# Residual and output transfers in four parts, layer norms over five steps of the down products

## What was changed

The residual loads and the stores of the layer norms' results go in four parts of two blocks (0.5 MB) each, every part with a semaphore of its own. A store part leaves after every second `lno` step. A load part waits for the store part of the same blocks only, and VectorE waits for a load part at every second product. In the first two groups of tiles the 18 steps of a tile's layer norm are spread over five list entries of the next tile's down products in place of eight. The final waits of both queues cover all four parts.

```diff
--- before.py
+++ after.py
@@ -255,7 +255,7 @@
             main = down_steps(("1", t))
             if t > 3 * p:
                 main.insert(1, ("st", ("1", t - 1), 7))
-            seq += spread(main, ln_steps(("1", t - 1)) if t > 3 * p else [], 1, 8)
+            seq += spread(main, ln_steps(("1", t - 1)) if t > 3 * p else [], 1, 5)
     for t in range(NT):
         prior = ("1", 5) if t == 0 else ("2", t - 1)
         main = [("glu", t, 0), ("st", prior, 7)]
...
@@ -314,7 +314,8 @@
     names = ("grp aev dev stat ybf ysq mean msq var std rstd sub mul lno lnf qadd kadd scb kzb st sz sbf bn ve mvs rs nmr gate mrg "
              "init cva un").split()
     sems = {n: Sem("s_" + n) for n in names}
-    dmas = {n: Sem("d_" + n) for n in (["cv", "mask", "bv", "uz", "hb", "hx", "la", "ls", "sa", "ss", "xt", "x2", "xc", "cst"]
+    dmas = {n: Sem("d_" + n) for n in (["cv", "mask", "bv", "uz", "hb", "hx", "xt", "x2", "xc", "cst"]
+            + [n + str(j) for n in ("la", "ls", "sa", "ss") for j in range(4)]
             + ["xb%d" % i for i in range(3)] + ["w%d" % i for i in range(NS1)] + ["f%d" % i for i in range(NS1)] + ["b%d" % i for i in range(NS1)]
             + ["c%d" % i for i in range(NCS)] + ["us%d" % i for i in range(NSH)] + ["sh%d" % i for i in range(NSH)]
             + ["cw"])}
...
@@ -814,7 +816,8 @@
 
                 def conv(t, cc):
                     if cc == 0:
-                        e.wait_ge(d_sa.s, d_sa[("1", 4) if t == 0 else ln_of(JOB[t - 1])])
+                        for j in range(4):
+                            e.wait_ge(d_sa[j].s, d_sa[j][("1", 4) if t == 0 else ln_of(JOB[t - 1])])
                     name = ("cv", t, cc)
                     evac(name, acc[:, cc, :], bank(name), AF.Identity, bias=cvc("conv_b", cc), scale=0.5)
                     e.wait_ge(s_aev.s, s_aev[name])
...
@@ -935,8 +938,8 @@
                     R = ffn_resid(f)
                     if oc == 0 and f == ("2", 7):
                         e.wait_ge(s_lnf.s, s_lnf[("2", 7), 7])
-                    elif oc == 0:
-                        by = d_la if R is acc else d_ls
+                    elif oc % 2 == 0 and f != ("2", 7):
+                        by = (d_la if R is acc else d_ls)[oc // 2]
                         e.wait_ge(by.s, by[f])
                     e.wait_ge(s_grp.s, s_grp[name])
                     if f[0] == "1":
...
@@ -1066,8 +1069,8 @@
 
                 def wo(t, oc):
                     name = ("wo", t, oc)
-                    if oc == 0:
-                        e.wait_ge(d_ls.s, d_ls["h", t])
+                    if oc % 2 == 0:
+                        e.wait_ge(d_ls[oc // 2].s, d_ls[oc // 2]["h", t])
                     e.wait_ge(s_grp.s, s_grp[name])
                     done(e.scalar_tensor_tensor(out=res[:, oc, :], in0=bank(name), scalar=0.5, in1=res[:, oc, :],
                                                 op0=ALU.mult, op1=ALU.add), name)
...
@@ -1162,10 +1165,11 @@
                         g, b = ("A_g1", "A_b1") if kind == "1" else ("A_g2", "A_b2")
                     s_lnf.up(e.tensor_scalar(out=R[:, kc, :], in0=R[:, kc, :], scalar1=cvc(g, kc), scalar2=cvc(b, kc),
                                              op0=ALU.mult, op1=ALU.add), (ln, kc))
-                    if kc == 7 and ln != ("2", 7):
-                        e.wait_ge(s_lnf.s, s_lnf[ln, 7])
+                    if kc % 2 and ln != ("2", 7):
+                        e.wait_ge(s_lnf.s, s_lnf[ln, kc])
                         to = {"1": hr, "2": hr2, "3": outT}[kind]
-                        (d_sa if R is acc else d_ss).up(e.dma_start(out=to[t], in_=R[:]), ln, 16)
+                        (d_sa if R is acc else d_ss)[kc // 2].up(
+                            e.dma_start(out=to[t, :, kc - 1:kc + 1, :], in_=R[:, kc - 1:kc + 1, :]), ln, 16)
 
                 d_xb[0].up(e.dma_start(out=xb[0][:], in_=xT[0]), 0, 16)
                 load_f1(0)
...
@@ -1281,8 +1286,14 @@
                         d_sh[n % NSH].up(e.dma_start(out=sh[32 * s:32 * s + 32, n % NSH, :].rearrange("c (g w) -> c g w", w=SHW),
                                                      in_=src), (n, s), 16)
 
-                def load_resid(by, to, src, key):
-                    by.up(e.dma_start(out=to[:], in_=src), key, 16)
+                def load_resid(by, to, src, key, free=None, kept=None):
+
+                    for j in range(4):
+                        if free is not None:
+                            e.wait_ge(free[0][j].s, free[0][j][free[1]])
+                        if kept is not None:
+                            e.wait_ge(kept[0][j].s, kept[0][j][kept[1]])
+                        by[j].up(e.dma_start(out=to[:, 2 * j:2 * j + 2, :], in_=src[:, 2 * j:2 * j + 2, :]), key, 16)
 
                 def load_job(t):
 
...
@@ -1311,19 +1322,15 @@
                             e.wait_ge(s_grp.s, s_grp["g", f, fc])
                             load_resid(*((d_la, acc) if f[1] == 0 else (d_ls, res)), xT[f[1]], f)
                         if f == ("2", 6) and fc == 4:
-                            e.wait_ge(d_sa.s, d_sa["3", 5])
-                            e.wait_ge(d_ss.s, d_ss["2", 6])
-                            load_resid(d_la, acc, hr2[6], f)
+                            load_resid(d_la, acc, hr2[6], f, (d_sa, ("3", 5)), (d_ss, ("2", 6)))
                     elif kind == "dn":
                         f, oc = a
                         if f[0] == "1" and 1 <= f[1] <= 4 and oc == 7:
                             t = f[1] + 1
                             if t % 2 == 0:
-                                e.wait_ge(d_sa.s, d_sa["1", t - 2])
-                                load_resid(d_la, acc, xT[t], ("1", t))
+                                load_resid(d_la, acc, xT[t], ("1", t), (d_sa, ("1", t - 2)))
                             else:
-                                e.wait_ge(d_ss.s, d_ss["1", t - 2])
-                                load_resid(d_ls, res, xT[t], ("1", t))
+                                load_resid(d_ls, res, xT[t], ("1", t), (d_ss, ("1", t - 2)))
                         if f == ("1", 3) and oc == 0:
                             e.wait_ge(s_grp.s, s_grp["u", ("1", 5), NFC - 1])
                             e.wait_ge(d_hb.s, d_hb["1", 0])
...
@@ -1345,13 +1352,10 @@
                             if f[0] == "1":
                                 load_resid(d_la, acc, xT[f[1]], f)
                             else:
-                                e.wait_ge(d_ss.s, d_ss["2", f[1]])
-                                load_resid(d_la, acc, hr2[f[1]], f)
+                                load_resid(d_la, acc, hr2[f[1]], f, None, (d_ss, ("2", f[1])))
                         if h == 6:
-                            e.wait_ge(d_ss.s, d_ss[("1", 5) if t == 0 else ("2", t - 1)])
                             by = d_sa if t % 2 == 0 or t > 5 else d_ss
-                            e.wait_ge(by.s, by["1", t])
-                            load_resid(d_ls, res, hr[t], ("h", t))
+                            load_resid(d_ls, res, hr[t], ("h", t), (d_ss, ("1", 5) if t == 0 else ("2", t - 1)), (by, ("1", t)))
                         if h == 7 and t + 1 < NT:
                             e.wait_ge(s_dev.s, s_dev["k", t, 7])
                             d_cst.up(e.dma_start(out=cst[:], in_=csd[t + 1]), t + 1, 16)
...
```

More of the change, by code:

```diff
@@ L428, in _emit @@
          s_scb, s_kzb, s_st, s_sz, s_sbf, s_bn, s_ve, s_mvs, s_rs, s_nmr, s_gate, s_mrg, s_init, s_cva, s_un) = sems.values()
-        d_cv, d_mask, d_bv, d_uz, d_hb, d_hx, d_la, d_ls, d_sa, d_ss, d_xt, d_x2, d_xc, d_cst = (
-            dmas[n] for n in ("cv", "mask", "bv", "uz", "hb", "hx", "la", "ls", "sa", "ss", "xt", "x2", "xc", "cst"))
+        d_cv, d_mask, d_bv, d_uz, d_hb, d_hx, d_xt, d_x2, d_xc, d_cst = (
+            dmas[n] for n in ("cv", "mask", "bv", "uz", "hb", "hx", "xt", "x2", "xc", "cst"))
+        d_la, d_ls, d_sa, d_ss = ([dmas[n + str(j)] for j in range(4)] for n in ("la", "ls", "sa", "ss"))
         d_xb = [dmas["xb%d" % i] for i in range(3)]
@@ L1233, in _ @@
                 assert k == len(CAST_ORDER), k
-                e.wait_ge(d_sa.s, d_sa.n)
-                e.wait_ge(d_ss.s, d_ss.n)
+                for j in range(4):
+                    e.wait_ge(d_sa[j].s, d_sa[j].n)
+                    e.wait_ge(d_ss[j].s, d_ss[j].n)
             @block.sync
```

## The program it belongs to

```python
def layer_norm(x, g, b):
    mu = jnp.mean(x, axis=-1, keepdims=True)
    var = jnp.mean(jnp.square(x - mu), axis=-1, keepdims=True)
    return (x - mu) * lax.rsqrt(var + LN_EPS) * g + b

def swiglu_ffn(h, w_gate, w_up, w_down):          # D_FF = 2816
    return (jax.nn.silu(h @ w_gate) * (h @ w_up)) @ w_down

x = layer_norm(alpha * x + 0.5 * swiglu_ffn(x, wg1, wu1, wd1), ln1_g, ln1_b)
m = hybrid_mixer(x, ...)   # q,k,v,g,glu_a,glu_b,gate_r,gate_c = x @ w_in + b_in;
                           # retention in chunks of 128, causal convolution of width 31 with its own layer norm,
                           # gated sum of both, @ w_out
x = layer_norm(alpha * x + m, ln2_g, ln2_b)
x = layer_norm(alpha * x + 0.5 * swiglu_ffn(x, wg2, wu2, wd2), ln3_g, ln3_b)
```

## Where the time went without the edit

| what | value |
|---|---|
| median of 3 runs | 4017.6 us |
| lowest and highest | 4014.93 and 4629.42 us |
| the profiled execution's own time | 4018.19 us |
| its span on the slowest core | 4016.6 us |
| spans of the 8 cores | 4000.8 to 4016.6 us |
| granted TensorE clock, mean of a core | 0.985 to 0.987 |
| TensorE busy | 3855.8 us, 96% |
| VectorE busy | 1711.4 us, 43% |
| ScalarE busy | 1252.3 us, 31% |
| GpSimd busy | 641.3 us, 16% |
| chain that ended last | PE 85%, DMA 6%, DVE 3%, issue 2% |

### One profiled run, no edit

The page is one execution under the profiler, slowest core; times in us unless marked ns, Lnnn a source line. Parts: engine busy times, 40 slices in busy tenths (PEclk is TensorE's granted clock), DMA queues, the critical chain, the costliest instruction groups (busy, mean ns, idle before and its releaser), DMA issues.

```text
span 4016.6 us, 62698 instructions; the slowest of 8 cores (4000.8 to 4016.6 us)
## 1 busy us (share of the span) xinstructions
PE 3855.8 (96%) x21248; PEld 1863.5 (46%) x21248; DVE 1711.4 (43%) x2784; ACT 1252.3 (31%) x1980; POOL 641.3 (16%) x626
## 2 busy tenths in 40 slices
PE   7998999879998999999999999999999999999995
PEld 3443444335444544554455455445544544554442
DVE  1124313436344544543554445445435644553332
ACT  1112212233233433332442343243324323432211
POOL 1002101112121112112110211121122112111100
PEclk9998999989999999999999999999999999999998
DMA  9688845797889858456735755574567457554552
GB/s 190 136 140 194 186 99 116 190 211 188 197 234 205 201 186 247 135 178 209 202 125 176 230 176 170 188 228 128 175 210 197 153 177 219 160 175 164 189 177 70
DMA packets 198178, 716.05 MB, mean 178 GB/s; under 512 B 22560, under 2 KB 63904, under 8 KB 185376
## 3 DMA queue, kind: packets, MB, share of 16 engines
q1 hardware_dynamic: 183120, 572.50, 47.2%
q0 software_dynamic: 12448, 122.76, 15.9%
q10 hardware_dynamic: 2304, 16.78, 1.2%
HBM read 695.64 MB, written 139.53 MB: 208 GB/s over the span
## 4 chain that ended last, share of the span: by engine, by line
PE 85%; DMA 6%; DVE 3%; issue 2%; SPq 1%; POOL 1%; ACT 1%; DVEq 0%; POOLq 0%; ACTq 0%
PE ps L517 58%; PE ps L548 12%; PE ps L609 5%; PE ps L583 3%; DMA U<-xT 2%; DMA udram<-U 1%; PE ps L560 1%; PE ps L562 1%; PE ps L610 1%; SPq L1281 1%; DMA hr<-U 1%; DVE U L973 1%; DMA U<-wbf 1%; DMA U<-udram 1%; PE ps L660 1%
## 5 line engine op out<-in xcount | busy, mean ns | idle before, releaser
L517 PE MATMUL ps<-U 128*128 128x512 bf16 x11648 | 2584.0, 380 | 28.3 <-DMA U<-wall 16.5
L517 PEld LDWEIGHTS ps<-U 128*128 128x128 bf16 x11648 | 1133.5, 98 | 1363.3 <-issue 45.7
L548 PE MATMUL ps<-U 128*128 128x512 bf16 x2816 | 633.5, 381 | 8.7 <-DMA U<-wbf 6.3
L746 ACT ACTIVATE U<-ps,cv 128x512 f32<-128x512 f32 (+1 forms) x576 | 391.2, 688 | 778.2 <-PE ps L517 339.1
L928 DVE SCALAR_TENSOR_TENSOR U<-sgt,ps 128x512 bf16<-128x512 f32 x352 | 241.6, 686 | 861.8 <-PE ps L517 821.8
L548 PEld LDWEIGHTS ps<-U 128*128 128x128 bf16 x2816 | 275.4, 98 | 337.0 <-issue 17.6
L746 ACT ACTIVATE sgt<-ps 128x512 f32<-128x512 f32 x352 | 210.4, 598 | 698.0 <-PE ps L517 697.7
L753 ACT ACTIVATE ysq<-U 128x512 bf16<-128x512 f32 x256 | 161.2, 630 | 782.6 <-DVE U L943 289.5
L1137 POOL TENSOR_TENSOR U<-U 128x512 bf16<-128x512 f32 x128 | 179.9, 1406 | 1190.7 <-DVE U L1002 1190.5
L1163 POOL TENSOR_SCALAR U<-U,cv 128x512 f32<-128x512 f32 x192 | 201.9, 1060 | 596.9 <-ACT U L800 372.3
L609 PE MATMUL ps<-U 128*128 128x256 bf16 x2048 | 267.5, 274 | 0.6 <-ACT U L746 0.6
(11 more groups left out here) (74 smaller groups left out, 2156.9 us busy)
## 6 DMA issues: line engine op xcount, KB each, us to landing
U<-wbf SPq DMA_DIRECT2D x811, 512.0 KB, 4.4
wbf<-wall POOLq DMA_DIRECT2D x89, 512.0 KB, 9.1
U<-udram SPq DMA_DIRECT2D x256, 135.0 KB, 5.1
hr<-U POOLq DMA_DIRECT2D x15, 2048.0 KB, 12.5
U<-hr SPq DMA_DIRECT2D x15, 2048.0 KB, 9.6
U<-wall POOLq DMA_DIRECT2D x33, 512.0 KB, 16.7
wbf<-U SPq DMA_DIRECT2D x33, 512.0 KB, 18.9
U<-xT SPq DMA_DIRECT2D x8, 2048.0 KB, 16.8
```

The costliest lines, as they stand in the source:

```text
L517: inst = e.matmul(ps[:, b, :], lhsT=w[:, k, :], rhs=src[:, k, :], start=(k == 0), stop=(k == n - 1))
L548: mm = e.matmul(ps[:, b, :], lhsT=ring[:, slot_of[g], r * P:(r + 1) * P], rhs=act[:, fc, :], start=(fc == 0), stop=(fc == NFC - 1))
L746: s_aev.up(e.activation(out=out, in_=in_, func=func, **kw), name)
```

## Expected

The kernel was taken as bound by TensorE, busy 96% of the span, so only its idle time could be won. 4017.6 less 40 (waits) and 8 (end) plus 4 given back made about 3974 us, range 3960 to 3994.

## Measured

New time over old: 0.9969, so close to no change.

The changed kernel took 4004.33 us (median of 13 runs) against 4016.8 us before (13 runs on the same chip). The ratio is 0.9969, 95% interval 0.9959 to 0.9979: 12 us faster where 43.6 us were forecast. In some executions all cores of a die ran at a lower granted clock; the two medians count them, and every ratio, run and comparison told here leaves them out.

A forecast was written before the change was run, and what follows sets the result against it.

The forecast's parts named there:

- two residual waits that vanish: TensorE's statistics matmul L560 waits behind VectorE's variance, 35.8 us in two pieces; both vanish, 40 us with clock, statistics and issue.
- 8 us from the end: Kernel's end: the last store, started 17.4 us before the close, shrinks to 0.5 MB with three more issues ahead; 8 us.
- 4 us given back: Five-step norms delay product evacuations and squares a little, and the DMA-crowded slice of 800 to 900 us comes sooner; 4 us lost.
- a quarter of each duration: First phase, third tile's residual: a quarter stored and a quarter loaded cost 5.1 + 3.6 us, against 20.35 and 14.49 whole.
- The rest of the kernel hides its residual transfers: Outside the two residual waits and the end, cutting the transfers gains nothing.
- The wait for the variance was the residual's store and load: First phase: one 2 MB store must land before one 2 MB load starts; only then can VectorE add and compute the variance.
- The granted clock: Product groups after the two waits ran at a lowered clock, 6.04 and 6.71 us against 4.75; 1.3 + 2.0 us come back.
- The way to slower: About 24 norms, 3.8 us of extra GpSimd issues each, delay TensorE's rotary additions: 91 us lost, 4061 us; slower by over 2% 0.02.

## Review

### Why the prediction was wrong

The prediction was that the kernel would be 43.6 us faster (3974 us): 40 us from two residual waits that vanish, 8 us from the end, less 4 us given back. It was 12 us faster, ratio 0.9969 (0.9959 to 0.9979), at 4004 us and so outside the range of 3960 to 3994. Each transfer of 2 MB (the store of a norm's result, the load of the next residual into the same buffer) went in four parts of 0.5 MB, and each norm of the first two groups of tiles was packed into five steps of the next tile's products in place of eight.

**The main cause: in the first group of tiles the quarters met DMA engines that were full.** The failed step was the price of a part, "a quarter of each duration", 5.1 us for the store and 3.6 us for the load. On the slowest core they took 14.72 and 30.21 us, and 15.4 us or more for the load on all cores. On that core the whole load of before (14.49 us) had been timed after the backlog: the copies of weight pieces that SyncE's queue carries to memory had landed at 340.8 us, ahead of it, and GpSimd's queue had 2.4% of the DMA engines' time. The early quarter starts within the backlog: the last copy landed at 365.9 us, 25 us behind the part's issue, and GpSimd's queue had 61.9%. (On four other cores of before the last copy landed 9 to 11 us after the whole load's issue, and the whole still took only 14.7 to 16.0 us.)

Earlier, at 280 to 300 us, GpSimd's converting transfers had 95% of the engines' time and SyncE's queue moved 0.53 MB. With the 12 weight casts of that stretch moved to a later stage, the load parts took 4.1 to 9.9 us and the wait vanished on all eight cores. So the wait isn't only the chain of store and load. With the third tile's load parts issued by ScalarE on its own queue, the first still took 12.0 to 22.7 us (30.2 us at most on SyncE's), so the backlog of SyncE's own queue is a part of it, not the whole.

Even with the casts moved, the first load part took 8.0 to 9.9 us where 3.6 had been counted; the first store part took 2.9 to 3.2 us. A quarter moves as many packets as the whole, 128, of 4 KB and not 16 KB. Where two queues had work, their packet counts were equal (183 and 183 in 5 us), so beside a busy queue small packets may cost a quarter much of what it saves in bytes. That is argued; no run changed the packets alone. Nor did any run move the casts in the kernel with whole transfers, so how much of the wait that alone would take away is open.

**Two waits expected gone, one gone.** In the second group no core waits any more. In the first group four cores still wait 16.2 to 18.3 us, four others 3.3 us or less. The four are those whose last weight copy landed at 363.0 to 365.9 us and not at 331.4 to 342.3; the part landed within 5 us of it. The prediction read the slowest core's trace as if all eight would follow it. The mean of the eight profiled spans fell by 27 us, from 4008.8 to 3981.6 us, but the kernel ends with the slowest core, and which cores stay slow changes from run to run.

**What the waits add up to.** TensorE's waits in the profiled executions, mean of the eight cores, us:

| TensorE waits for | before | after |
|---|---|---|
| the variance (the residual) | 36.1 | 9.3 |
| the cast of a product | 11.7 | 23.4 |
| the convolution's shifted copies, loaded from memory | 18.6 | 4.1 |
| GpSimd's rotary additions | 12.1 | 17.9 |

The last two rows are terms that the prediction's sum put at nothing: "The rest of the kernel hides its residual transfers, so nothing comes from there." The waits for the shifted copies, in the first two tiles of the mixer, shrank by 12 to 16 us on every core; what shrank them wasn't tested.

**Packing was mis-sized.** The prediction gave back 4 us for five steps and the crowded stretch together. The norm's arithmetic, some 13 us on VectorE, now stands ahead of the third product; behind each of the four norms TensorE pauses for 1.4 to 2.9 us (4.4 us for one of them on four cores), and on core 7 the group behind the first pause took 6.60 us in place of 4.91. With eight steps again, and all else of the change kept, the ratio was 0.9941 (0.9921 to 0.9960), about 11 us better, by intervals that just touch. The packing also bought nothing: the first store part left no later with eight steps (by 323.8 to 324.9 us, against 322.8 to 325.7).

**The end was mis-sized.** Eight us were expected from storing the output in parts. The tail behind the last product shrank from 40.0 to 36.1 us, by 4. The issue-to-end time fell by 7.5 us, but the last issue came 3.5 us later after that product, because every store issue and the wait ahead of it stand between GpSimd's scalings.

**What held.** The wait for the variance was the residual's store and load, as read: in the second group core 7's first part was loaded in 7.75 us where the whole took 17.73, and no core waits. The granted clock came back where the waits went: 0.990 to 0.992 on the four cores with 3.3 us or less of them, 0.986 or 0.987 before.

**The way to slower came true in part.** Three more store issues a norm were feared to delay TensorE through GpSimd's rotary additions by up to 91 us. Those waits grew from 18.3 to 22.9 us on core 7, and from 9.5 to 11.8 us to 20.5 to 24.2 us on the three other slow cores (1, 2 and 5); on the four fast cores they are 12.8 to 14.7 us. Outside the longest of them, which is there in both kernels, the slow cores have 6.8 to 12.1 us and the fast ones 1.0 us or less. The chain of waits on core 7 after, ahead of one of 3.69 us that ends at 2674.8 us:

```profile
2670.58 1.52 POOL U L1166 x2
2672.14 0.47 issue
2672.63 0.60 POOL hr L1172
2673.26 1.28 POOL U L1140
```

A pair of scalings and a store issue stand ahead of the addition that TensorE waits for. No run put the single store issue back, so the issues' share in these waits isn't shown.

The sum for core 7: up to the second group's gate products it lost 9.2 us. By the long block of gate and output products that ends the mixer's first tile (begun at 1091.73 before, 1074.45 after) it was 17.3 us ahead, so 26.5 us were won in between, the second wait's 16.6 among them. Another 7.5 us are two waits for the convolution's shifted copies (at 871 and 881 us before) that are gone, and 4.0 us the first wait for a rotary addition (14.8 and 10.8 us). By the same block of the last tile (3655.33 and 3644.61) it was 10.7 ahead: 6.6 us were lost on the way, where two of the tiles took about 5 us longer each. In these two TensorE waits 4.18 and 3.69 us for a rotary addition (1.1 us and nothing before). It ended 14.7 ahead with the 4 us of the tail.

### What to carry to other kernels

A part of a transfer doesn't cost its share of the whole's duration: it costs what is queued and running when it starts, and it may move as many packets as the whole. Before cutting one to start it earlier, look at the DMA share and the packets of each queue in the stretch where the parts will run, and move what can run later. Look also at what the engine that issues the parts does in between: its next instruction may be one that TensorE waits for. Judge the gain on every core, since the slowest decides; and spread a norm's arithmetic over as many products as the buffers allow unless a row shows that something waits for its end.

### What the runs showed that I had not expected

Where both had work, the queues shared the engines by packets, not by bytes: on core 7 at 280 to 300 us 160 packets of GpSimd's queue carried 2.10 MB and took 95.0% of the engines' time, 157 of SyncE's 0.53 MB and 7.0%. SyncE's 11 copies of 0.5 MB to memory on core 7 then took 22.6 to 84.2 us to land; with the casts moved away, 17.1 to 28.4 us.

On core 7 a pause of TensorE of 2.85 us, behind the first norm in five steps, was enough to slow what followed: the next group of 22 matmuls took 6.60 us in place of 4.91, in a window (315 to 326 us) whose granted clock was 0.90, between the levels of 1.2 and 2.4 GHz.
